# Order of TensorE's work within one step of latent attention (group B)

## What was changed

Within a step of group B's loop on TensorE, the block of the second products of two steps ago is moved from the end of the step to its beginning. Before, a step issued: score products of step i, a piece of the next head if one is due, second products of step i-2. After, it issues: second products of step i-2, score products of step i, the piece. Every instruction, buffer and semaphore is the same; no other engine's program is changed.

```diff
         for i in range(256 + 2):
+            if i >= 2:
+                h, qh, kt = B_SEQ[i - 2]
+                g = 2 * h + qh
+                if kt == 0:
+                    slot(("acc", "b", l, g), 2 + g % 2)
+                    w.wait_ge("vm", T.at("vm", ("b", l)))
+                freed(("sb", l, i - 2))
+                for n in range(2):
+                    ins = e.matmul(t.SL[2 + g % 2][:, n * 512:(n + 1) * 512], t.vB[h % 2][:, kt, :],
+                                   t.PT[(i - 2) % 4][:, n * 512:(n + 1) * 512], start=(kt == 0), stop=(kt == 15))
+                ins.then_inc(*T.up("pv", ("b", l, i - 2)))
             if i < 256:
                 h, qh, kt = B_SEQ[i]
                 s = slot(("sb", l, i), i % 2)
...
                 ins.then_inc(*T.up("full%d" % s, ("sb", l, i)))
                 if h < 7 and i % 32 in UNIT_AT:
                     prep(l, h + 1, UNIT_AT[i % 32])
-            if i >= 2:
...
-                ins.then_inc(*T.up("pv", ("b", l, i - 2)))
```

## The computation

```python
q_b = concat([qfull[..., :64], rope(qfull[..., 64:], pos)])     # 96 wide
k_b = concat([kv[..., :64], k_rot])                             # 96 wide
v_b = kv[..., 64:]                                              # 64 wide

def one(qi):
    sc = jnp.einsum('bhqe,bhke->bhqk', qi, k).astype(jnp.float32) * scale
    return jnp.einsum('bhqk,bhkv->bhqv', jax.nn.softmax(sc, axis=-1), vf)
```

## Baseline

| | us |
|---|---|
| time, median of 3 runs | 3945.5 (3945.44 to 3946.81) |
| the profiled execution, its own time | 3945.6 |
| its span on the slowest core | 3943.9 (all cores 3937.9 to 3943.9) |
| TensorE matmuls busy | 3731.9 (95%) |
| ScalarE busy | 1685.1 (43%) |
| VectorE busy | 1648.8 (42%) |
| exponentials of group B, L985 | 496.7 for 512, mean 1.021 |
| score products, L699 | 306.7 for 1024 |
| second products, L712 | 306.2 for 1024 |
| granted TensorE clock, mean | 0.972 to 0.975 of full speed |

### One profiled run, no edit

One profiled execution on the slowest core, in us unless ns is written; L12 is line 12 of the kernel. 1 busy time (PEld: TensorE's weight loads), 2 busy tenths in 40 slices (PEclk: granted clock), 3 DMA queues, 4 the chain that ended last, 5 costly groups with the idle time before them and its releaser, 6 DMA issues.

```text
span 3943.9 us, 48357 instructions; the slowest of 8 cores (3937.9 to 3943.9 us)
## 1 busy us (share of the span) xinstructions
PE 3731.9 (95%) x17656; PEld 1561.4 (40%) x17656; DVE 1648.8 (42%) x1884; ACT 1685.1 (43%) x1756; POOL 226.3 (6%) x270
## 2 busy tenths in 40 slices
PE   6999988999998999999999999699999899999998
PEld 2444433334322334444444444233352233344444
DVE  3433245551456874121231212555316588531214
ACT  4100124885678982101121011288837699511012
POOL 0100000000010000000000000100000100000000
PEclk8999998999999999999999999899999899999999
DMA  6344332011133110332333333300112421023423
GB/s 127 65 60 65 42 48 19 17 25 25 58 76 64 39 38 11 45 42 29 30 41 37 42 42 36 35 12 18 25 34 66 83 60 39 9 32 31 46 33 106
DMA packets 289267, 172.70 MB, mean 44 GB/s; under 512 B 156752, under 2 KB 267856, under 8 KB 288464
## 3 DMA queue, kind: packets, MB, share of 16 engines
q0 software_dynamic: 231584, 116.93, 22.5%
q1 hardware_dynamic: 57456, 52.70, 4.7%
HBM read 237.09 MB, written 17.63 MB: 65 GB/s over the span
## 4 chain that ended last, share of the span: by engine, by line
PE 83%; DVE 7%; ACT 4%; issue 3%; DMA 2%; SPq 0%; DVEq 0%; ACTq 0%; POOLq 0%
PE ps L592 31%; PE ps L613 15%; PE ps L699 5%; PE ps L712 5%; PE ps L629 4%; PE ps L822 4%; PE ps L846 3%; PE ps L766 3%; PE ps L788 2%; PE ps L775 2%; DVE arena L1155 2%; PE ps L798 2%; PE ps L762 2%; ACT arena L985 2%; PE ps L733 1%
## 5 line engine op out<-in xcount | busy, mean ns | idle before, releaser
L592 PE MATMUL ps<-arena 128*128 128x512 bf16 x5632 | 1241.9, 383 | 26.8 <-DVE arena L1155 26.8
L592 PEld LDWEIGHTS ps<-arena 128*128 128x128 bf16 x5632 | 549.8, 98 | 717.5 <-issue 65.4
L1024 ACT ACTIVATE arena<-ps 128x1024 bf16<-128x1024 f32 x736 | 724.1, 1022 | 160.3 <-PE ps L766 84.1
L953 ACT ACTIVATE arena<-ps 128x1024 f32<-128x1024 f32 x176 | 180.3, 1024 | 1336.4 <-PE ps L592 1336.4
L613 PE MATMUL ps<-arena 128*128 128x512 bf16 x2816 | 615.9, 379 | 0.0
L1183 DVE TENSOR_TENSOR arena<-arena,ps 128x1024 bf16<-128x1024 f32 x176 | 214.7, 1221 | 859.9 <-PE ps L592 859.9
L985 ACT ACTIVATE arena<-ps 128x1024 bf16<-128x1024 f32 x512 | 496.7, 1021 | 125.7 <-PE ps L699 123.6
L613 PEld LDWEIGHTS ps<-arena 128*128 128x128 bf16 x2816 | 275.6, 98 | 332.2
L1367 DVE SCALAR_TENSOR_TENSOR ps<-arena,ps 128x1024 f32<-128x1024 f16 x256 | 314.0, 1228 | 114.8 <-PE ps L788 107.9
L1197 DVE SCALAR_TENSOR_TENSOR arena<-ps,arena 128x1024 f32<-128x1024 f32 x128 | 156.8, 1225 | 467.5 <-PE ps L613 467.5
L699 PE MATMUL ps<-arena 96*128 96x512 bf16 x1024 | 306.7, 381 | 4.1 <-ACT arena L985 1.1
(11 more groups left out here) (107 smaller groups left out, 2312.8 us busy)
## 6 DMA issues: line engine op xcount, KB each, us to landing
arena<-i_dist POOLq DMA_DIRECT2D x60, 512.0 KB, 4.3
arena<-ffn_w_gate POOLq DMA_DIRECT2D x44, 512.0 KB, 8.9
arena<-ffn_w_up POOLq DMA_DIRECT2D x44, 512.0 KB, 12.8
arena<-i_den SPq DMA_DIRECT2D x64, 256.0 KB, 3.6
arena<-ffn_w_down POOLq DMA_DIRECT2D x32, 384.0 KB, 7.8
arena<-ffn_w_down POOLq DMA_DIRECT2D x32, 320.0 KB, 5.8
arena<-x SPq DMA_DIRECT2D x16, 512.0 KB, 16.6
i_dist<-arena SPq DMA_DIRECT2D x64, 128.0 KB, 1.7
```

The lines of the kernel that those rows point to most:

```text
L592: ins = e.matmul(t.SL[s][:, n * 512:(n + 1) * 512], t.wgu[b][:, g_, c, j * 128:(j + 1) * 128], t.hT[:, c, tq * 512:(tq + 1) * 512], start= ...
L1024: e.activation(t.PT[i % 6], t.SL[s], AF.Exp).then_inc(*T.free(s, key))
```

## On the chip

Run time went up by 1.7%.

The kernel with the change takes 1.0166 times the time of the kernel before (95% interval 1.0149 to 1.0184). On a median of 3946.15 us before that is 4011.7 us, or 65.5 us more. The interval lies wholly above 1, so the kernel is slower.

A forecast was written before the change was run, and what follows sets the result against it. Group B's loop through ScalarE and TensorE was taken as the bound. The last head's 5.8 us and 20 us for seven heads make 26 us a layer, 52 us for two: 3945.5 + 52 = 3998 us, range 3978 to 4016.

The forecast's parts named there:

- The rate of the two engines: Group B: an exponential every 0.97 us on ScalarE, two pairs 0.87 us on TensorE, a piece adding 0.43 to 0.65 us.
- The loop of 2.29 us: One score buffer in group B: 2.29 us for two steps, 1.15 us a step against 0.97, 0.18 us more without pieces.
- The heads with pieces: Group B, heads with pieces: about 38.1 us after against 35.2 us before, 2.9 us a head, 20 us for seven.
- The strongest way to the other side: In group B, pieces' 60 us of starvation go while the pair in front is hidden; near 3920 us; faster 0.04.

## Looking back

### Why the prediction was right, and which term was too small

**The cause.** The kernel is slower by 1.66% (65.5 us of 3946.15) because a pair of second products, 0.43 us on TensorE, now stands between the end of an exponential and the score products that feed a later one. In the 32 steps without pieces a turn of two steps went from 1.91 us to 2.35 us: exponential 1.02, handover to TensorE 0.15, second products 0.43, score products 0.60, handover to ScalarE 0.15. Without the second products the same sum is 1.92 us, the turn before. The order of before already ran in this loop, so the inserted 0.43 us is paid in full. Three runs bear on it. With only one of the two matmuls moved ahead the turn measured 2.13 us and the kernel 1.0078 times the time before, about half of the loss. With the new order in the last head alone it took 1.0034 times the time before, 13.4 us for two layers: that head grew by 7.3 us a layer, and the steps at the switch gave back 0.5. With a third score buffer for 12 steps of the changed kernel the turn stayed at 2.35 us.

**What the change really changes.** The repeating order of TensorE's work is the same before and after: scores, piece if due, second products, scores. Only the distance differs. Before, the second products behind the scores of step i belong to step i-2, whose exponential had ended before those scores could start. After, they belong to step i-1, whose exponential is still running. The slack was one step, and the change used it up. In the old order the scores wait for an exponential only because it frees their buffer; whether a third buffer would help there was not run. The Trainium skill says in "Trainium Architecture — The Big Picture", section "Inside one NeuronCore", that each engine has its own instruction stream and synchronizes only through semaphores. The traces agree: each engine goes on 0.15 us after the work of the other that it waits for has ended. Within TensorE's own stream the order counts: with a third buffer free, the scores still started behind the second products, and ScalarE stood idle for 0.41 us each turn.

**The rate of the two engines.** The prediction took ScalarE at 0.97 us an exponential and TensorE at 0.87 us for two pairs, plus a piece. TensorE's figure held. ScalarE's did not: 0.97 was read as 4.84 us divided by five exponentials, but the row is four distances of 0.955 us and one duration of 1.02 us, and 0.955 us isn't ScalarE's own pace either. Where its input is ready, the next exponential starts 0.92 us after the last one, in a row of two that lasts 1.94 us. The 0.955 us is the old order's loop, 1.91 us for two steps. The busy shares hide this: in 28 us without pieces before, both engines show 28.00 us busy, since a matmul and an exponential both last longer than the distance to the next. Behind the change both wait: in 29 us without pieces ScalarE was busy 23.72 us and TensorE 23.83 us.

**The loop of 2.29 us.** The prediction's loop of one score buffer was exponential, handover, second products, scores, handover. Its form held; the sum was 2.35 us. The term that was too small is the exponential: taken as 0.97 us, a row divided by its five exponentials, where the loop has to wait for the end of one, 1.02 us after its start. The handover of 0.15 us to TensorE was read rightly. The other side of the difference was off too: the prediction set the loop against 0.97 us a step, taken for ScalarE's rate, where the old order's loop gave 0.955. So the loss a step was (2.35 - 1.91) / 2 = 0.22 us and not 0.18, and the last head lost 7.0 us a layer by its turns (7.3 with its end) and not 5.8.

**The heads with pieces.** Here lies most of what was missing: 2.9 us a head were forecast and 3.7 measured, in 14 heads some 10.6 of the 13.5 us. The prediction walked a head to 38.1 us after, and set this against 35.2 us before, which it had not walked but added up from the idle time in the trace. Measured were 39.1 and 35.4, so the walk fell short by 1.0 us. Why is an estimate and no run: I stepped through a head in TensorE's order, each instruction starting when TensorE is free and its exponential ended 0.15 us ago, with 0.43 us a pair and 0.60 + 0.15 us from the start of the scores to the next exponential. With an exponential of 0.97 us, query pieces at 0.65 us and key and value pieces at 0.43 us this gives 34.2 us before and 37.9 after. With key pieces at the 0.65 us that they cost (the last section has the rows) it gives 35.1 and 38.6. With an exponential that lasts 1.02 us and lets the next start after 0.92, and value pieces at 0.47, it gives 35.3 and 39.1. The prediction does not say how it priced each piece. But the difference comes to 3.5 to 3.8 us in each of the three pairs: had both sides been walked with the same terms, their errors would have mostly cancelled.

**The strongest way to the other side** was that the pieces' starvation would go, since a piece would stand where the next second products wait anyway. This came true in part. Pieces made a head 4.9 us longer before (35.4 against 32 steps of 0.955, 30.6) and make it only 1.6 us longer now (39.1 against 37.5), a gain of 3.3 us a head. It was outweighed: the moved pair costs 32 steps of 0.2175 us in each of eight heads, 55.7 us a layer, and the gain in seven heads is 23.1 us a layer. The difference, 32.6 us a layer, is the stage's growth, measured as 32.2 and 32.6 us.

**The sum.** Predicted were +52 us (3998 us, range 3978 to 4016), measured +65.5 us (4011.7 us). The direction, the place and the loop were right, and the measured time lies inside the range. The amount was a fifth too small: the exponential in the loop was 0.05 us too short, the pace of before was not seen to be a loop itself, and the walk of a head with pieces was set against a figure that was not walked.

**A reading that would have misled.** In the steps without pieces the changed trace shows the same gap of ScalarE, 0.41 us, in every turn. The Trainium skill says in "Perfetto Trace Analysis", section "Optimization Strategy", that consistent bubbles can mean that there isn't enough SBUF or PSUM for the next tile. The run with a third PSUM buffer for the scores shows that these buffers aren't the cause here. It is the order of the work ahead of the scores.

### What to carry to other kernels

When an engine feeds another one and also consumes its output, ask of each instruction ahead of the feeding one what it waits for. If it waits for the event that releases the feeding one, or a later one, its whole length goes into the loop; if its input was ready earlier, it costs only its share of the engine. Two orders that look alike can differ just in how many steps the consumer lags, so write out the repeating sequence with step numbers before judging a reordering. Price a loop with an instruction's duration to its end (1.02 us here) and a saturated engine with the distance between starts (0.92 us); a row of several merged instructions, divided by their number, is neither. An engine that shows no idle time can still be paced by a loop. And price before and after by the same working, since a term misread by a few hundredths of a microsecond is multiplied by some hundred turns.

### What the runs showed of the hardware that was not expected

Two matmuls of 512 columns with 64 columns of weights (the key pieces, L672) between products with 128 columns of weights cost 0.65 us and not 0.43. The timeline of core 2 after, start to start: 0.53 us from the scores to the piece (2821.24 to 2821.77), then 0.55 us to the second products (2822.32), where each would be 0.43 us between full-width pairs (2822.32 to 2822.76 is 0.44).

```profile
2821.24 0.59 PE L710 MATMUL ps<-arena 96*128 96x512 bf16 x2
2821.77 0.62 PE L672 MATMUL ps<-arena 128*64 128x512 bf16 x2
2822.32 0.60 PE L699 MATMUL ps<-arena 128*128 128x512 bf16 x2
...
2822.76 0.60 PE L710 MATMUL ps<-arena 96*128 96x512 bf16 x2
```

The trace before has the same spacing, 0.52 and 0.55 us, so the change did not bring it. Why the change of width costs about 0.1 us on each side was not tried.
